# Leaving out the matmuls of constants in a two-layer decoder step

### What does this kernel compute?

```python
def even_layer_mixer(xn, q0, past, w_in, g_q, g_k, w_out):
    q, k, v = (xn @ w_in)                      # 3 x 16 heads of 64
    o_sb = stick_breaking_attention(q[:8], k[:8], v[:8], q0)
    o_mb = moba_attention(q[8:], k[8:], v[8:], q0)      # block-sparse softmax
    return concat(o_sb, o_mb) @ w_out, new_kv

def odd_layer_mixer(xn, q0, past, win_buf, ...):
    q, kvs, gates = split(xn @ w_in)           # 16 query heads, 4 kv heads
    k_cmp, v_cmp = compress_blocks(kv)         # silu(flat @ w1) @ w2
    o = g0 * compressed + g1 * selected + g2 * window   # three softmaxes
    return o @ w_out, new_kv, new_state

for layer in range(2):
    h = h + mixer(rms_norm(h, g_mix))
    h = h + swiglu(rms_norm(h, g_ffn), w_gu, w_down)
```

### What does the change do?

The helper and its nine calls are deleted. Every other instruction and every wait stays, in the same order.

```diff
-            def fill(bank, n, w=512):
-                for _ in range(n):
-                    mm(bank[:, 0:w], C("ident"), ct[:, 0:w], start=True, stop=True)
...
                     if j < NH // 2:
                         if j >= 2:
                             pe.wait_ge(a_oe[0], j - 1)
-                        fill(ps[4 + j % 2], 1, 256)
                         turn_w(2 * j)
-                        fill(ps[4 + j % 2], 1, 256)
                         turn_w(2 * j + 1)
...
                 for j in range(NH // 2 + 1):
-                    if j == 1:
-                        fill(ps[6], 1)
                     if 1 <= j and j + 1 < NH // 2:
                         prompt_scores(j + 1)
...
-                    if j < 2:
-                        fill(ps[6], 2)
                     if j < NH // 2:
                         turn_w(2 * j)
                         turn_w(2 * j + 1)
...
                         pe.wait_ge(k_a[0], 64)
                         pe.wait_ge(k_d[0], 64)
-                        fill(ps[6], 7)
...
                 if g >= 1:
                     values1(g - 1)
-                if g == 0:
-                    fill(ps[5], 2)
...
                 if g == 3:
                     pe.wait_ge(r_ps[1], 4)
-                    fill(ps[0], 1)
                 turn_weights1(g)
...
             values1(3)
-            fill(ps[0], 1)
             turn_o(1, 3)
```

### What did one profiled run look like?

How to read it: one execution, slowest core, us unless ns; L and a number is a source line. 1 busy time by engine, 2 the same in 40 slices (tenths; PEclk the granted TensorE clock), 3 DMA queues, 4 the chain that set the end, 5 groups by cost and what they waited for, 6 DMA issues and landing times.

```text
span 1326.1 us, 25458 instructions
## 1 busy us (share of the span) xinstructions
PE 1240.2 (94%) x9852; PEld 986.8 (74%) x9852; DVE 743.0 (56%) x1580; ACT 283.3 (21%) x691; POOL 241.4 (18%) x327
## 2 busy tenths in 40 slices
PE   7998898969799989999999999988889899999998
PEld 4454576738578778899999965565545479999998
DVE  1803745676467451676875529466444218678744
ACT  2123634421021111100000011357534310000000
POOL 0103000043323411111211111043013121121100
PEclk9998999989899999999999999999899999999999
DMA  8337798788858680353526442462147655454351
GB/s 275 136 110 259 254 327 306 258 254 269 238 169 260 226 302 26 120 173 128 185 94 210 163 141 71 130 182 65 49 152 241 221 186 164 135 159 139 131 175 37
DMA packets 151068, 236.07 MB, mean 178 GB/s; under 512 B 10627, under 2 KB 113283, under 8 KB 150531
## 3 DMA queue, kind: packets, MB, share of 16 engines
q1 hardware_dynamic: 138914, 203.09, 47.0%
q0 software_dynamic: 7872, 29.26, 6.8%
q10 hardware_dynamic: 4160, 2.10, 0.6%
HBM read 229.09 MB, written 13.64 MB: 183 GB/s over the span
## 4 chain that ended last, share of the span: by engine, by line
PE 81%; DVE 5%; SPq 4%; ACT 4%; DMA 3%; issue 3%; POOL 0%; DVEq 0%; ACTq 0%
PE ps L836 21%; PE ps L615 12%; PE ps L864 11%; PE ps L575 9%; PE ps L913 6%; PE ps L802 5%; DMA ring<-in_cache_kv 3%; PE ps L814 2%; PE ps L726 2%; SPq L554 2%; PE ps L1079 2%; SPq L439 2%; ACT big L1220 2%; PE ps L621 2%; PE ps L778 1%
## 5 line engine op out<-in xcount | busy, mean ns | idle before, releaser
L615 PE MATMUL ps<-ring,xT 128*128 128x512 f32 (+1 forms) x384 | 160.0, 572 | 0.4 <-DMA ring<-in_w_in 0.4
L913 PEld LDWEIGHTS ps<-big,proj 128*128 128x128 f32 x896 | 128.5, 189 | 8.5 <-issue 7.3
L913 PE MATMUL ps<-big,proj 128*128 128x168 f32 (+1 forms) x896 | 134.1, 307 | 0.4 <-ACT qT L1220 0.4
L615 PEld LDWEIGHTS ps<-ring,xT 128*128 128x128 f32 x384 | 69.9, 192 | 78.8 <-issue 77.2
L836 PE MATMUL ps<-kT,proj 128*128 128x144 f32 x960 | 124.1, 286 | 0.0
L836 PEld LDWEIGHTS ps<-kT,proj 128*128 128x128 f32 x960 | 120.3, 190 | 0.0
L575 PE MATMUL ps<-ct,ring 128*128 128x128 f32 x704 | 99.6, 282 | 10.0 <-DVE big L1698 5.0
L1220 ACT ACTIVATE big<-ps 128x512 f32<-128x512 f32 (+2 forms) x158 | 84.5, 552 | 106.9 <-PE ps L575 106.0
L575 PEld LDWEIGHTS ps<-ct,ring 128*128 128x128 f32 x704 | 76.0, 142 | 40.7 <-issue 25.4
L2223 POOL TENSOR_TENSOR big<-rows 128x576 f32<-128x576 f32 x22 | 51.0, 2318 | 261.4 <-DVE rows L1816 228.1
L836 PE MATMUL ps<-xT,ring 128*128 128x144 f32 x640 | 84.9, 286 | 0.0
(11 more groups left out here) (312 smaller groups left out, 2056.3 us busy)
## 6 DMA issues: line engine op xcount, KB each, us to landing
ring<-in_cache_kv SPq DMA_DIRECT2D x128, 512.0 KB, 5.9
ring<-in_w_gu SPq DMA_DIRECT2D x44, 1024.0 KB, 7.7
ring<-in_w_in SPq DMA_DIRECT2D x11, 2048.0 KB, 8.4
ring<-in_w_down SPq DMA_DIRECT2D x16, 1408.0 KB, 6.3
ring<-in_cache_kv SPq DMA_DIRECT2D x128, 128.0 KB, 3.6
ring<-in_cache_kv POOLq DMA_DIRECT2D x128, 128.0 KB, 3.5
ring<-in_w_out SPq DMA_DIRECT2D x4, 2048.0 KB, 8.0
ring<-in_state_win SPq DMA_DIRECT2D x16, 512.0 KB, 5.6
```

Of the source, the lines that this page charges most:

```text
L615: last = mm(ps[b + t][:, 0:w], xT[:, k, t * P:(t + 1) * P], src[:, k, :], start=k == 0, stop=k == KD - 1)
L913: last = mm(cmp_out(u, si, n), w, XS[(4 * kp + si) % XB][:, o, 0:n], start=o == 0, stop=o == 7)
```

### How fast was the old version?

| | before |
|---|---|
| three timed runs | 1320.9, 1331.58, 1332.32 us |
| profiled execution | 1327.75 us, span 1326.1 us |
| TensorE matmuls busy | 1240.2 us (94%) |
| VectorE, ScalarE, GpSimd busy | 743.0, 283.3, 241.4 us |
| granted TensorE clock, mean | 0.981 of full speed |
| TensorE's share of the chain that ended last | 81% |

### What did the forecast say?

The prediction took TensorE to bound the kernel overall, though it mostly waits where the deleted matmuls stand. From 1331.6 us it took off 4 us gained and added 8 us for the clock: 1335.6, taken as 1335, range 1322 to 1347 us.

### Did it help?

Change in run time: +0.49%.

Without the matmuls of constants the kernel takes 1333.7 us (median of 20 runs, 1324.6 to 1341.7), against 1326.7 us (median of 20 runs, 1319.8 to 1333.2) for the kernel before: ratio 1.0049, 95% interval 1.0026 to 1.0073. It is slower by half a per cent, some 6.5 us by the ratio (the medians stand 7.0 us apart). Of the three runs of before that were known ahead (median 1331.6 us) two lay high in that spread. In the source eight calls went, not nine: two of them stand in a loop and make the three calls at the start of layer 1's prompt attention.

What follows compares the result with a forecast made beforehand.

Steps and rivals of the forecast that it cites:

- The forecast gain, at most 7 us and 4 of them real: Constant matmuls on the chain of waits in both prompt attentions: 7 us at most, 4 us counted as gained.
- The forecast of half clock for much of layer 0's prompt attention: Layer 0's prompt attention: a pair's own work grows from about 3 to 5 or 6 us; 4 us lost with its end.
- The forecast of a few microseconds at half clock at the start of the output projection: Output projection at 1059 us, among five later gaps: half clock for a few microseconds, 0.5 to 1.5 us lost at each.
- The forecast that the seven ahead of the compression bring nothing: Before the compression: the seven end at about 283 us, TensorE then still idles 13 us for cache pages; nothing gained.
- a net loss of 4 us: Whole kernel: 4 us gained on the chain against 8 us lost to the clock, 1335.6 us, taken as 1335.
- The strongest counter-case: Whole kernel: remaining matmuls are dense enough to hold the clock, the chain's 7 us come out, 1324.6 us.

### Why the time rose, and the prediction beside it

**The main cause** is TensorE's clock. Without the matmuls of constants TensorE idles where it did dummy work before, is granted half clock more often, and what follows runs slow, in part in stages that TensorE alone bounds (layer 1's output projection, busy from end to end, takes 48.8 us and not 47.15). The mean granted clock fell from 0.983 to 0.967, about 45 to 88 us of a run at half clock, and the time rose by 6.5 us (ratio 1.0049, 1.0026 to 1.0073). With all these matmuls kept in their places but only 16 columns wide the kernel lost the same (ratio 1.0048, clock 0.965), so it is their work and not their instructions that paid.

**Where the time goes.** Profiles of eight kernels (before, after, and six that keep a part of the constant matmuls or all of them narrow) give the stages. Layer 1's output projection, where TensorE never waits, takes 47.15 us in the three that keep all nine constant matmuls of layer 1 at full width, and 48.8 us in the five others. Layer 1's sample attention takes 100.3 to 100.4 us with them and 101.4 to 101.5 without. In layer 0 the forty transposes of cached keys right behind the prompt attention take 4.88 us in the three kernels with layer 0's sixteen and in the kernel without any, and 5.58, 5.83, 6.29 and 6.32 us in the four others, where the half clock reaches into them. The prompt attention and the stage of the cached keys together (start of the first to end of the second) take 155.4 to 156.8 us in the three kernels with layer 0's sixteen, and 155.2, 155.8, 159.0, 159.2 and 159.3 us in the five without them at full width: the loss of up to 3 us comes in some executions and not in others, and part of it is a second stretch at half clock deep in the key stage, which two of the three kernels with the sixteen have as well. Put back alone, layer 0's group leaves a ratio of 1.0035 (1.0008 to 1.0061) and layer 1's one of 1.0035 (1.0011 to 1.0059), so neither alone brings the time back; with both in place and only the seven ahead of the compression left out the ratio was 0.9978 (0.9952 to 1.0004).

**The forecast gain, at most 7 us and 4 of them real: too high.** The forecast added up the dummy matmuls that lie on the chain of waits, and took half of them as won. Little came back. In layer 0's prompt attention the first turn comes 4.3 us after the first scores with or without the dummy ahead of it, for it waits for VectorE's weights (idle 2.09 us before, 2.72 us after); the stage shrank from 43.4 to 43.0 us. In layer 1's prompt attention nothing came back before the third pair's scores. They started 14.7 us after the stage's first scores without the dummies, and 16.3 us in the trace of the kernel before, but there TensorE had been at half clock for 3 us ahead of the first of the dummies; in the trace of the kernel that leaves out only the seven ahead of the compression, at full clock and with every dummy of this stage in place, they started at 14.7 us too. Without the dummies the half clock then came: from these scores to the turns behind them 2.86 us passed where 1.51 us had, to the dummy matmul. The first product with the values came at 23.45 us, against 22.56 us in that third kernel and 24.11 us in the kernel before. A dummy matmul on the chain is no gain as large as itself if its removal uncovers a wait on another engine just behind it.

**The forecast of half clock for much of layer 0's prompt attention, which makes a pair's own work longer than VectorE's and with the stage's end costs 4 us: the half clock came, the step from it to the time failed.** Time at half clock there rose from about 10 to 21 us of 43, in other kernels up to 27 (44.0 us at 0.69), yet the stage took 42.8 to 44.6 us in the five kernels without these matmuls at full width, against 43.1 to 43.4 in the three with them. VectorE's work still set most of its pace. The means differ by 0.3 us. What cost showed stands behind it, in the forty turns of the cached keys: 0.9 us on average over the five.

**The forecast of a few microseconds at half clock at the start of the output projection, 0.5 to 1.5 us for each such place: right in kind.** It measured 1.7 us there, a little above the range, and 1.1 us in layer 1's sample attention. But the reason given, that a dummy covers the gap of 1.1 us right ahead of it, is too narrow: with the dummy matmul in that gap put back alone the projection still took 48.8 us. The fall depends on more of what TensorE did before.

**The forecast that the seven ahead of the compression bring nothing: held.** With only these put back the whole loss stays (ratio 1.0053), and leaving them out alone costs nothing (0.9978, 0.9952 to 1.0004): TensorE waits 13.2 us for pages behind them, and 20.4 us where they are out.

**The sum.** The forecast was a net loss of 4 us; the measured ratio gives 6.5 us, in an interval of 3.5 to 9.7. The forecast time of 1335 us lies near the measured 1333.7 partly by luck: it started from a median of three runs that was 4.8 us above that of twenty, and its gain of 4 us and its cost in layer 0's prompt attention, also 4 us with the stage's end, were both too large and cancelled. The strongest counter-case, that the clock would hold and 7 us come out, did not happen.

The Trainium skill, "TensorE: Matmul & The Clock Gate", Part 1, section "What's actually happening", states that the array's clock has two levels, 1.2 and 2.4 GHz, with the low one as its default. The traces agree on the two levels: 2-us windows at 0.50 and 1.00, and the same forty turns in 6.29 us (3.2 of their first 5.0 us at half clock) and 4.88 us. The Trainium skill, the same page, section "Terms", puts the penalty at the throttled time times one minus the clock ratio, here a half. Where TensorE is busy throughout that fits: 3.2 us at half clock would be 1.6 us and cost 1.4. Over the run it does not: 43 us more at half clock would be 21 us, and 6.5 were measured. In layer 0's prompt attention 10 us of it cost nothing, as TensorE waited for VectorE there; how the rest divides between such waits and what the removed matmuls gave back is not shown. Nor does the loss follow the clock as it does from run to run: among the 35 runs of the kernel before, those at a mean clock of 0.987 took 1320.3 to 1322.8 us and those at 0.977 to 0.979 took 1326.7 to 1333.4 us, some 8 us for 0.009, where between the kernels 0.016 came with 6.5 us.

**What stays open.** The stage differences of layer 0's attention (+1.4 us, means of five and three traces) and of layer 1 from its prompt attention to the end of its output projection (+1.9 us: four traces with none of its nine at full width against three with all) make some 3.3 us of the 6.5, and some of the 1.4 may be chance, as the second stretch at half clock in the key stage comes with and without the sixteen. The compression stage, which holds no dummy matmul behind the seven, scatters more than that from trace to trace (146.1 to 154.5 us for its longer part). It took 154.5 us in a kernel with layer 0's sixteen alone put back, whose twelve runs fall into five of 1326.5 to 1329.1 us and seven of 1332.8 to 1337.6 us. Whether the missing dummy matmuls make such a long compression more frequent, which could be a part of the loss, one trace of each kernel cannot tell.

### What carries over to other kernels?

Where TensorE waits for other engines just ahead of a stage that it alone bounds, ask what it is granted when that stage starts; dummy matmuls in the gaps can be worth more than they cost, and narrow ones (16 columns here, ratio 1.0048) were worth nothing. Judge such fillers by the length of the stages behind them and by the mean clock of many runs: the clocks of single runs, 0.977 to 0.987 before and 0.962 to 0.974 after, did not overlap, where the times overlapped by 9 us. Fillers in front of a wait that is long anyway, as the seven here, can go.

### What did the runs show of the hardware that was not expected?

A stage can run at half clock for half its length at no cost (layer 0's prompt attention took 43.0 us with 21 us at half clock and 43.4 us with 10, though 44.0 us with 27), and the same gap can leave the clock alone or not: with 1.1 us of dummy work and then idle gaps of under 1 us it stayed at 1.00 in the kernel before and fell to 0.50 in the kernel with that one put back, which had been at half clock some 10 us earlier. In the key stage of layer 0 the same gap of 2.41 us, between the same instructions, was followed by half clock in the kernel before (eight turns in 1.97 us) and not in the kernel after (1.09 us).

The clock also fell in stages that the change does not touch. These windows are of the compression in the kernel with layer 1's nine and in that with layer 0's sixteen put back:

```profile
368.35:515.78 147.43, 140.91 (x1102) 119.76 (x1103) 82.36 (x130) 21.39 (x66) 40.85 (x44) 0.97 0.66 216
```

```profile
362.96:517.48 154.52, 147.37 (x1103) 124.49 (x1104) 82.02 (x130) 21.39 (x66) 40.76 (x44) 0.93 0.63 209
```

The idle time is about the same (6.5 and 7.2 us), the clock 0.97 and 0.93, and the stage 7.1 us longer: as much as the whole effect studied here. The kernel that keeps all but the seven had 0.93 and 154.4 us in its trace as well.
